# A hybrid encoder layer on one core: the output projection in three split products, with the first LayerNorm's normalising and v's bias on ScalarE and one order of keys

**Profiler page.** The page is one execution under the profiler, slowest core; times in us unless marked ns, Lnnn a source line. Parts: engine busy times, 40 slices in busy tenths (PEclk is TensorE's granted clock), DMA queues, the critical chain, the costliest instruction groups (busy, mean ns, idle before and its releaser), DMA issues.

```text
span 1868.4 us, 22523 instructions
## 1 busy us (share of the span) xinstructions
PE 1634.1 (87%) x7297; PEld 1258.5 (67%) x7298; DVE 1339.2 (72%) x1805; ACT 806.5 (43%) x1410; POOL 360.5 (19%) x329
## 2 busy tenths in 40 slices
PE   3874698999999998897499999999999999999940
PEld 3664586577657864644378888888888877788830
DVE  4898878997899679443789474657364888475937
ACT  5214232323242311221477364546353777365735
POOL 1422002300230000000022122222121321122228
PEclk7995899998999899788599999999999999999975
DMA  8693234233422351203389678858785999669966
GB/s 283 199 313 124 90 119 185 108 124 119 180 91 110 116 214 56 79 23 125 112 291 378 193 251 288 284 175 299 229 291 155 363 379 368 215 221 304 363 194 262
DMA packets 145865, 386.43 MB, mean 207 GB/s; under 512 B 17486, under 2 KB 27887, under 8 KB 138638
## 3 DMA queue, kind: packets, MB, share of 16 engines
q1 hardware_dynamic: 131662, 334.31, 48.9%
q0 software_dynamic: 14144, 51.39, 11.5%
HBM read 312.27 MB, written 73.40 MB: 206 GB/s over the span
## 4 chain that ended last, share of the span: by engine, by line
PE 64%; DVE 20%; issue 5%; DMA 5%; ACT 4%; POOL 3%; SPq 0%; DVEq 0%; ACTq 0%; POOLq 0%
DVE big L1717 11%; PE bank L1170 9%; PE bank L1172 9%; PE bank L1171 9%; PE bank L743 8%; PE bank L813 6%; PE bank L1185 4%; PE bank L1187 4%; PE bank L1186 4%; DMA arena<-in_w_dram 4%; PE bank L1151 2%; PE bank L828 2%; PE bank L834 1%; POOL rf L716 1%; PE bank L843 1%
## 5 line engine op out<-in xcount | busy, mean ns | idle before, releaser
L1717 DVE SCALAR_TENSOR_TENSOR big<-big,cols 128x512 f32<-128x512 f32 x480 | 366.0, 818 | 3.2
L2176 DVE TENSOR_TENSOR rest<-arena,high 128x1024 fp32r<-128x1024 f32 x256 | 300.3, 1220 | 54.7 <-ACT high L1554 54.2
L1170 PE MATMUL bank<-high,xeh 128*128 128x512 f32 x768 | 305.2, 397 | 14.5 <-DVE xel L2168 14.4
L743 PE MATMUL bank<-xTh,ring 128*128 128x512 f32 x896 | 292.2, 402 | 11.7 <-DVE big L1689 7.5
L1172 PE MATMUL bank<-high,xel 128*128 128x512 f32 x768 | 301.0, 392 | 0.0
L1171 PE MATMUL bank<-rest,xeh 128*128 128x512 f32 x768 | 300.5, 391 | 0.0
L1554 ACT CAST high<-arena 128x1024 fp32r<-128x1024 f32 x256 | 253.4, 1053 | 48.5 <-DMA arena<-in_w_dram 32.9
L813 PE MATMUL bank<-arena,big 128*128 128x512 f32 x512 | 230.1, 603 | 1.6 <-ACT big L1322 1.6
L743 PEld LDWEIGHTS bank<-xTh,ring 128*128 128x128 f32 x896 | 172.6, 193 | 54.8 <-DVE big L1689 8.0
L743 PE MATMUL bank<-xTl,ring 128*128 128x512 f32 x448 | 177.4, 396 | 0.0
L1170 PEld LDWEIGHTS bank<-high,xeh 128*128 128x128 f32 x768 | 145.2, 189 | 45.4 <-issue 16.6
(11 more groups left out here) (208 smaller groups left out, 2236.1 us busy)
## 6 DMA issues: line engine op xcount, KB each, us to landing
arena<-in_w_dram SPq DMA_DIRECT2D x96, 2048.0 KB, 14.4
ring<-wi_d SPq DMA_DIRECT2D x42, 1024.0 KB, 4.9
wi_d<-ring SPq DMA_DIRECT2D x14, 1024.0 KB, 7.6
res_d<-big SPq DMA_DIRECT2D x16, 512.0 KB, 3.0
arena<-res_d SPq DMA_DIRECT2D x16, 512.0 KB, 5.6
x_d<-arena SPq DMA_DIRECT2D x16, 512.0 KB, 2.7
sum_d<-arena SPq DMA_DIRECT2D x16, 512.0 KB, 3.6
arena<-sum_d SPq DMA_DIRECT2D x16, 512.0 KB, 10.0
```

Of the source, the lines that this page charges most:

```text
L743: m = pe.matmul(dst, w[:, a, :], b_[:, k, :], start=(k == 0 and j == 0), stop=(k == KD - 1 and j == 2))
L1170: pe.matmul(dst[:, :], xeh[:, k, :], wh13[s][w][:, k, :], start=(k == 0), stop=False)
L1717: m = dve.scalar_tensor_tensor(mix[c % 2][:, ct, :], u[:, ct, k:k + T], w, mix[c % 2][:, ct, :], ALU.mult, ALU.add)
L2176: dve.tensor_tensor(wl[s][w][:, k2, :], we[s][w][:, k2, :], f32(wh13[s][w][:, k2, :]), ALU.subtract)\
```

**Old kernel.**

- time, median of 3: 1871.09 us (1870.65 to 1872.15)
- the profiled execution, its time: 1870.14 us
- its span on the core: 1868.4 us
- PE (TensorE) busy: 1634.1 us, 87%
- DVE (VectorE) busy: 1339.2 us, 72%
- ACT (ScalarE) busy: 806.5 us, 43%
- POOL (GpSimd) busy: 360.5 us, 19%
- chain that ended last: PE 64%, DVE 20%, issue 5%, DMA 5%, ACT 4%, POOL 3%
- plain float32 products of the output projection (L813): 230.1 us of PE
- conv taps (L1717): 366.0 us of DVE

**Reference program.**

```python
x = layer_norm(x, ln_in_g, ln_in_b)                     # the "first LayerNorm"
proj = x @ w_in[l] + b_in[l]                            # 1024 x 1792
a, gt = proj[..., :c1], proj[..., c1:c2]
q, k, v = proj[..., c2:c3], proj[..., c3:c4], proj[..., c4:]
conv_out = conformer_conv(a, gt, w_dw[l], ...)          # GLU, causal depthwise conv of width 31, LayerNorm, silu
attn_out = swa_gqa_sinks(q, k, v, sinks[l])             # window of 2 chunks of 64, 8 q heads, 2 kv heads
mix = jnp.concatenate([conv_out, attn_out], axis=-1) @ w_out[l] + b_out[l]   # 1024 x 1024
x = layer_norm(ALPHA * x + mix, ln_mix_g[l], ln_mix_b[l])
ffn = hier_moe(x, ...)                                  # top-1 of 4 groups, top-2 of its 8 experts, SwiGLU
x = layer_norm(ALPHA * x + ffn, ln_ffn_g[l], ln_ffn_b[l])
```

**Change tried.**

- Output projection: w_out and the mixed activations (convolution and attention) are split into a high part and a rest, and each half is made of 24 fp32r matmuls where it was 8 float32 ones. The high parts are copied on ScalarE, the rests subtracted on VectorE (activations) and GpSimd (weights).
- Half of w_out in split form (columns 512 to 1023) is stored to DRAM and comes in through the ring of w_in's tiles once a period; the other half stays on chip. The first ring loads of the next chunk wait until the last output half that reads the ring is done, and so do the loads of the first expert's weights.
- For chunks 1 to 3 the first LayerNorm's normalising moves from VectorE to ScalarE, with -mean*rstd made on GpSimd.
- The bias of v is added on ScalarE where v is copied out ahead of its transposes; v is transposed twice (even and odd alignment), and ScalarE copies both. VectorE's part in this goes away.
- One order of keys: even chunks of 64 score both key blocks with one matmul, as odd ones did.
- The gate's sigmoid is written into u's own buffer; VectorE's runs of taps are cut at other places; the software DMA scratch is 4096.

```diff
-        wout = arena[:, wout_at:wout_at + KD * D].rearrange("p (k n) -> p k n", k=KD)
+        NWO = KD // 2
+        wo = [twin(f"wo{p}", arena_at, wout_at + p * 2 * D, 4, 512) for p in range(NWO)]
+        wo_raw = [arena[:, wout_at + (2 * p + 1) * D:wout_at + (2 * p + 2) * D].rearrange("p (k n) -> p k n", k=2)
+                  for p in range(NWO)]
+        wo_d = nc.dram_tensor("wo_d", (NWO, P, 2 * D), F32).ap()
+        ringw = [twin(f"ringw{i}", arena_at, i * 2 * D, 4, 512) for i in range(NRING)]
+
+        def ring_of(p):
+
+            return (NW + p) % NRING
+
+        def wo_part(n, p):
+
+            return ringw[ring_of(p)] if n else wo[p]
+
+        OUT_MID = ((0, 0), (1, 0), (0, 1), (1, 1), (2, 1), (2, 0), (3, 1), (3, 0))
+        OUT_LAST = ((0, 0), (0, 1), (1, 0), (1, 1), (2, 0), (2, 1), (3, 1), (3, 0))
+        RING_LAST = 7
+
+        def out_order(c):
+
+            return OUT_LAST if c == NCH - 1 else OUT_MID
+
+        def out_both(c, j):
+
@@ -459,43 +501,79 @@
                     load_x(1, 1)
             for i in range(NRING):
                 sp.wait_ge(tile_out[i], 16 * ((NW - 1 - i) // NRING + 1))
-            for k in range(CT):
-                sp.dma_start(wout[:, k, :], w_out[0][k * P:(k + 1) * P, :]).then_inc(S["ld_wout"], 16)
-            for kv in range(NKV):
-                r0 = CONV + kv * GQ * HD
-                sp.dma_start(wout[kv * HD:(kv + 1) * HD, CT:KD, :],
-                             w_out[0][r0:r0 + GQ * HD, :].rearrange("(g d) n -> d g n", d=HD))\
-                  .then_inc(S["ld_wout"], 16)
+            def load_wout(n):
+
+                cols_n = slice(n * 512, (n + 1) * 512)
+                for p in range(NWO):
+                    if 2 * p < CT:
+                        sp.dma_start(wo_raw[p], w_out[0][2 * p * P:(2 * p + 2) * P, cols_n]
+                                     .rearrange("(k p) n -> p k n", p=P)).then_inc(S["ld_wout"], 16)
+                    else:
+                        for kv in range(NKV):
+                            r0 = CONV + kv * GQ * HD + (2 * p - CT) * HD
+                            sp.dma_start(wo_raw[p][kv * HD:(kv + 1) * HD, :, :], w_out[0][r0:r0 + 2 * HD, cols_n]
+                                         .rearrange("(g d) n -> d g n", d=HD)).then_inc(S["ld_wout"], 16)
+
+            def store_wout():
+                for p in range(NWO):
+                    sp.wait_ge(S["wo_lo"], p + 1)
+                    sp.dma_start(wo_d[p], f32(wo[p][:, :, :].rearrange("p k n -> p (k n)"))).then_inc(S["wo_out"], 16)
+
+            def load_wout_ring(c):
+
+                for p in range(NWO):
+                    wait_used(sp, c + 1, NW - NRING + p)
+                    sp.dma_start(f32(ringw[ring_of(p)][:, :, :].rearrange("p k n -> p (k n)")), wo_d[p])\
+                      .then_inc(ring_in[ring_of(p)], 16)
+
+            load_wout(1)
+            store_res(1, 0)
+            load_tile(1, 0)
+            load_tile(1, 1)
+            store_res(1, 1)
+            load_tile(1, 2)
+            load_tile(1, 3)
+            load_x(1, 2)
+            load_x(1, 3)
+            store_res(1, 2)
+            store_res(1, 3)
+            load_x(2, 0)
+            load_x(2, 1)
+            store_wout()
+            load_tile(1, 4)
+            sp.wait_ge(S["wo_out"], 16 * NWO)
+            load_wout(0)
+            for n in range(NRING + 1, NW):
+                load_tile(1, n)
+            load_wout_ring(0)
             def period(c):
-                if c:
-                    for j in range(NRT):
-                        load_res(c - 1, j)
+                for j in range(NRT):
+                    load_res(c - 1, j)
                 store_res(c + 1, 0)
-                load_tile(c + 1, 0)
-                load_tile(c + 1, 1)
                 store_res(c + 1, 1)
-                load_tile(c + 1, 2)
-                load_tile(c + 1, 3)
                 load_x(c + 1, 2)
                 load_x(c + 1, 3)
-                if c:
-                    store_x2(c - 1, 0)
+                store_x2(c - 1, 0)
                 store_res(c + 1, 2)
-                if c:
-                    load_res(c - 1, 3)
-                    store_x2(c - 1, 1)
+                load_res(c - 1, 3)
+                store_x2(c - 1, 1)
                 store_res(c + 1, 3)
                 if c + 2 < NCH:
                     load_x(c + 2, 0)
                     load_x(c + 2, 1)
-                if c:
-                    store_x2(c - 1, 2)
-                    store_x2(c - 1, 3)
+                sp.wait_ge(S["o_done"], 8 * (c - 1) + RING_LAST)
+                load_tile(c + 1, 0)
+                load_tile(c + 1, 1)
+                store_x2(c - 1, 2)
+                load_tile(c + 1, 2)
+                load_tile(c + 1, 3)
+                store_x2(c - 1, 3)
                 for n in range(NRING, NW):
                     load_tile(c + 1, n)
-
-            for c in range(NCH - 1):
+                load_wout_ring(c)
...
-            load_w1(0, 0, 0)
-            load_w3(0, 0, 0)
-            load_w2(0, 0, 0)
             for n in range(4 * c - 4, 4 * c + 4):
                 store_x2(n // 4, n % 4)
                 if n + NRT < NT:
                     load_res((n + NRT) // 4, (n + NRT) % 4)
+                if n == 4 * c + 2:
+                    sp.wait_ge(S["v_done"], NCH)
+                    sp.wait_ge(S["o_done"], 8 * c + RING_LAST)
+                    load_w1(0, 0, 0)
+                    load_w3(0, 0, 0)
+                    load_w2(0, 0, 0)
             sp.wait_ge(S["o_done"], 8 * NCH)
             for s in range(NRT):
...
             def ln1_rstd(c, j):
-                rstd("ln1_var", "ln1_rs", 4 * c + j, 0)
+                n = 4 * c + j
+                if c == 0:
+                    rstd("ln1_var", "ln1_rs", n, 0)
+                else:
+                    pool.wait_ge(S["ln1_done"], n)
+                    rstd("ln1_var", "ln1_pw", n, 0)
+                    pool.wait_ge(S["ln1_pw"], n - TT + 1)
+                    pool.tensor_scalar(ln1_nb[:, 0:1], mv[:, 0, 0:1], rs[:, 0:1], -1.0, ALU.mult, ALU.mult)\
+                        .then_inc(S["ln1_rs"], 1)
             def ln2_rstd(c, j):
                 rstd("ln2_var", "ln2_rs", 4 * c + j, 1)
...
+            def wout_rest(n):
+                for p in range(NWO):
+                    pool.wait_ge(S["wo_hi"], NWO * (1 - n) + p + 1)
+                    pool.tensor_tensor(wo[p][:, 2:4, :], wo_raw[p], f32(wo[p][:, 0:2, :]), ALU.subtract)\
+                        .then_inc(S["wo_lo"], 1)
...
             def v_transposes(c):
+                if c == 0:
+                    pe.wait_ge(S["c_halo"], 3)
                 pe.wait_ge(S["vT_ready"], c + 1)
-                for j in range(TT):
-                    m = pe.transpose(PR[2][:, j * P:(j + 1) * P], pT[:, j, :], ident[:, :])
+                for bank_v, first in ((PR[2], AC), (PR[3], 0)):
+                    for j in range(TT):
+                        m = pe.transpose(bank_v[:, j * P:(j + 1) * P], vT_all[:, first + j * P:first + (j + 1) * P],
+                                         ident[:, :])
                 m.then_inc(S["vtr_done"], 1)
...
             def scores(c, a):
@@ -777,12 +880,10 @@
                     for gp in range(2):
                         q = qT[:, a, gp * P:(gp + 1) * P]
                         o = (kv * 2 + gp) * P
-                        if a % 2:
+                        if first:
+                            m = pe.matmul(SB[:, o + AC:o + P], q, kT[:, kv, cur:cur + AC], start=True, stop=True)
+                        else:
                             m = pe.matmul(SB[:, o:o + P], q, kT[:, kv, cur - AC:cur + AC], start=True, stop=True)
-                        else:
-                            m = pe.matmul(SB[:, o:o + AC], q, kT[:, kv, cur:cur + AC], start=True, stop=True)
-                            if not first:
-                                m = pe.matmul(SB[:, o + AC:o + P], q, kT[:, kv, cur - AC:cur], start=True, stop=True)
                 m.then_inc(S["s_done"], 1)
@@ -807,11 +906,20 @@
             def out_half(c, i):
-                j, n = i // 2, i % 2
+                j, n = out_order(c)[i]
+                rows = slice(j * P, (j + 1) * P)
+                dst = PR[i % 4][:, :]
                 for k in range(KD):
-                    mt = mix[c % 2] if k < CT else mixa
-                    m = pe.matmul(PR[i % 4][:, :], mt[:, k % CT, j * P:(j + 1) * P],
-                                  wout[:, k, n * 512:(n + 1) * 512], start=(k == 0), stop=(k == KD - 1))
+                    if n and k % 2 == 0:
+                        r = ring_of(k // 2)
+                        loads = (NW - 1 - r) // NRING + 2
+                        pe.wait_ge(ring_in[r], 16 * loads * (c + 1 if c < NCH - 1 else c))
+                    hi = (mixch if k < CT else mixah)[:, k % CT, rows]
+                    lo = (mixcl[c % 2] if k < CT else mixal)[:, k % CT, rows]
+                    w = wo_part(n, k // 2)
```

(146 more changed lines are left out.)

132 lines of the change are left out of this document (82 added, 50 removed).

**Effect.** Slower: a run takes 2.1% more time than it did.

The changed kernel takes 1909.3 us (median of 4, 1907.8 to 1912.0) against 1870.9 us before: a ratio of 1.021, 95% interval 1.019 to 1.022. That is 38 us slower, where 35 us less were forecast. In the profiled execution the span grew from 1868.4 to 1910.3 us.

The account below looks back on a forecast made before the run. TensorE was taken as the main limit ahead of the experts, with VectorE close behind in the middle periods. Terms 8 + 8 + 18 + 5 - 3 = 36 us gave a forecast of 1836 us, range 1818 to 1856 us.

Parts of the forecast that it names:

- An output half gives 1.33 us: Output projection: a half takes 5.54 us as 24 split products against 6.87 in plain float32; 32 halves give 43 us.
- The single order of keys: Attention scores: fewer matmuls, partly given back by v's doubled transposes; about 5 us gained, as an estimate.
- VectorE's load stays the same, so a middle period gives 8 us: Two middle periods: VectorE loses 5.3 us and gets 5.0 per chunk, so each shrinks only by slack, 8 us not 11.
- w_out's split costs 3 us in the first periods: First periods: the ring's new waits and w_out's extra trip to DRAM cost perhaps 3 us.
- The last period gives 18 of its 21 us: Last period before the experts: output halves save 21 us, of which 18 remain, as last halves await a copy and subtraction.
- The way to the other side: Every period: strongest way to a slower time, TensorE held up over 12 us each, about 1880 us; slower had chance 0.07.
- the ring's waits: Next chunk's tiles load only once the ring is free; with w_out's first-period split, could hold TensorE over 12 us each period.

**Why the prediction was wrong.**

The forecast was 1836 us, 35 us less than before (its terms add up to 36); it became 1909.3, 38 us more. The main cause is that TensorE waits in every period for the convolution, and that ScalarE's sigmoid was tied to that same moment. Counted from the start of the period, VectorE finishes the convolution 10 us later than before in the first period, 10 and 13 us later in the middle ones and 5 us later in the last. With the taps put back ahead of the boundaries and the sigmoid in a free buffer the kernel took 1871.5 us in place of 1909.3; with the weights' rests subtracted on VectorE as well it took 1862.3, against 1870.1 for the kernel before beside it. So 47 of the 73 us between forecast and outcome are these three things, which were altered each by itself and together. By periods, the two middle ones missed what was forecast for them by some 35 us together, the last one by 18, the first one by 16.

**An output half gives 1.33 us.** Nearly right. A half took 5.8 us (383.3 to 389.1 us in the trace) where it had taken 7.0: 1.2 us. TensorE's busy time fell by 32.5 us in all. The single order of keys was put at 5 us with v's doubled transposes; as work it is worth more. The scores of one block of 64 queries with an even number took 1.9 us (417.3 to 419.2 us before) and take 1.06 us now, at the full clock. For 16 such blocks, less 2 us for the transposes, that makes some 11 us of work, an estimate. Little of it can show in the time, for the reason that follows.

**VectorE's load stays the same, so a middle period gives 8 us.** The first part held: VectorE is busy for 1337.5 us after 1339.2. The second was the step that failed. The 8 us came from no row, and a total says nothing on when the work stands in the period. The change begins a middle period with 60 of the 124 taps done, where it had been 74, so 14 taps of 0.67 us, 9.4 us, moved from the boundary into the stretch ahead of the convolution's mean. In the trace the last tap ended 101.4 and 100.3 us after the period's first output half before, and 110.9 and 113.3 us after it now. At the boundary VectorE stands idle for 9.5 us instead. TensorE came to the router 10 and 8 us earlier than before, and what it needed there became free later. So the middle periods grew by 8.4 and 10.4 us. With the taps alone put back the kernel took 1881.2 us.

**The sigmoid's buffer.** The prediction did not name it, though the list of what the change does has it: with the sigmoid written into u, ScalarE has to wait for the halo copy behind the last tap (11.4 us), and holds back the copy for which TensorE then waits 14.6 us in each middle period. With a free buffer alone the kernel took 1891.8 us; TensorE's wait went over, in part, to the last tap itself.

**w_out's split costs 3 us in the first periods.** It cost far more: the first period grew by 19.4 us. GpSimd subtracts the rests in two batches of four instructions, about 10 us each, and VectorE's instructions beside them take up to 2.9 us in place of 0.67. From the product at 191.65 to the next reduction at 211.50 us there are 19.9 us for work that takes 11.3 us by its usual durations (one product of 0.6 and 16 taps of 0.67), so 8.5 us are lost in the first batch. With the same subtractions on VectorE, which takes 4.6 us for four, the kernel took 1902.6 us. The Trainium skill, on the page "SBUF — State Buffer", section "Who interferes with whom", says that a VectorE instruction with two inputs in SBUF contends with a GpSimd instruction that reads SBUF. This trace agrees: taps and products with two such inputs took 2.8 to 2.9 us beside GpSimd's 2.4 to 2.8 us instructions. The trace of the kernel before shows it too: beside a GpSimd instruction of 2.73 us one tap took 2.88 us, and the 13 taps ahead of a period's end took 14.38 us, 1.1 us each.

```profile
296.87 2.73 POOL L602 TENSOR_TENSOR big<-big 128x1024 f32<-128x1024 f32 x1
297.27 2.88 DVE L1717 SCALAR_TENSOR_TENSOR big<-big,cols 128x512 f32<-128x512 f32 x1
```

Not all of the 19.4 us is settled: with that cured and the other two as well the first period still took 185.8 us against 172.5, and 9 us of that are the subtractions themselves. With 13 us more where 3 were allowed for, that period is the largest part of the 26 us by which this kernel is still above the forecast.

**The last period gives 18 of its 21 us.** It gave nothing (186.4 for 185.9 us). TensorE's share of busy time, 171 of 186 us, was read as its limit. But the period has three parts. To the convolution's mean, where the last tap decides, it took 56.8 us before and 61.8 after. From there to the first output half that waits for the chunk's own convolution, over variance, broadcast and silu, which go to and fro between the engines, it took 59.7 and 62.5; the wait ahead of that half grew from 1.6 to 6.5 us, as it now stands behind the subtraction of the activations. Only the rest is bound by output halves, and it fell from 69.4 to 62.1 us. So 7 us were won where TensorE set the pace and 8 lost ahead of it. A run that left out one of the three products (and most of the second batch of w_out's rests) says the same: the middle periods became only 0.7 and 3.1 us shorter, the last one 17.8.

**What comes on top.** Behind the router's wait, which ran from 420.5 to 435.1 us, the granted clock is at its lower level for a while. In stretches of 2 us it is 0.50 of full speed, which is 1.2 GHz, from 424 to 442 us, and at 1.00, 2.4 GHz, from 444 us on:

```profile
440.00:442.00 2.00, 2.00 (x4) 0.93 (x3) 0.00 (x0) 0.00 (x0) 0.00 (x0) 0.50 0.00 0
444.00:446.00 2.00, 2.00 (x15) 1.60 (x14) 1.26 (x3) 0.59 (x1) 0.00 (x0) 1.00 0.00 0
```

The router's 16 matmuls took 3.63 us there, where they took 1.97 us at the same place before. Over a middle period the mean granted clock fell from 0.96 and 0.95 to 0.90 and 0.89, in the last period from 0.90 to 0.81. So a wait costs more than its own length, and TensorE's busy time shows less of a saving than its work: 155.3 us for 171.4 in the last period, at a lower clock.

**The way to the other side.** The prediction named the ring's waits and w_out's split as the danger, with about 1880 us. The ring was harmless: no wait of TensorE in the middle and last periods was ended by a DMA; the largest were these (waits of TensorE, 290 to 920 us: us in all, times, longest).

```profile
PE bank L936 <- ACT arena L1362: 48.0, 14, 14.6
PE bank L824 <- ACT big L1407: 10.6, 2, 6.3
PE bank L942 <- DVE big L1887: 8.7, 1, 8.7
PE bank L920 <- DVE mixcl L1940: 6.5, 1, 6.5
```

The split was a danger, but by way of VectorE and not of TensorE, and it was the smaller one. The second line is the first LayerNorm's normalising, which the change moved to ScalarE. At the transposes of x behind it TensorE waits for 15.5 us in the two middle periods, and for 14.3 us with the taps and the buffer altered, where it waited for 9.3 us before. No run moved the normalising back by itself, so its share in what is left is open.

**What to carry to other kernels.**

When a change makes the busiest engine faster, look for the event of another engine that it meets next, and follow that event's time through the diff: it counts where in the period work stands, not how much there is. When two buffers are made one, write down which event the new wait stands behind, and what is queued behind the waiter on its own engine. Work handed to GpSimd was not free for VectorE here, where both read two operands from on-chip memory: four subtractions of 128x1024 took GpSimd 10.8 us and cost VectorE 8.5, more than the 4.6 it needs for them itself.

**What was not expected of the hardware.**

GpSimd's reach into VectorE's time: small instructions suffer as well. In the second batch of GpSimd's subtractions of w_out's rests, which began at 270.19 us, a 128x4 operation with two on-chip inputs took 1.99 us, and the next one 2.33, where each takes 0.16 us otherwise, while the reduction from PSUM ahead of them kept its 0.69 us and the 128x4 operation with a single tensor input its 0.16 us (timelines of GpSimd and VectorE of the changed kernel):

```profile
270.19 9.84 POOL L712 TENSOR_TENSOR wo<-arena,wo 128x1024 fp32r<-128x1024 f32 x4 [21.79 <-ACT wo L1463]
269.92 0.69 DVE L1904 TENSOR_REDUCE mx<-bank 128x4 f32<-128x512 f32 x1 [2.14 <-PE bank L886]
270.64 1.99 DVE L1906 SCALAR_TENSOR_TENSOR mm_<-mx,sink_b 128x4 f32<-128x4 f32 x1
272.66 2.33 DVE L1909 TENSOR_TENSOR sk<-sink_b,mm_ 128x4 f32<-128x4 f32 x1
274.91 0.16 DVE L1910 TENSOR_SCALAR negm<-mm_ 128x4 f32<-128x4 f32 x1
```
